# Low parts of the first 64 expert slabs moved from GpSimd to VectorE, between the pieces of a routing whose index recovery is packed in 16 bits

**Trace summary.** One profiled execution on the slowest core, in us unless ns is written; L12 is line 12 of the kernel. 1 busy time (PEld: TensorE's weight loads), 2 busy tenths in 40 slices (PEclk: granted clock), 3 DMA queues, 4 the chain that ended last, 5 costly groups with the idle time before them and its releaser, 6 DMA issues.

```text
span 4431.8 us, 84335 instructions
## 1 busy us (share of the span) xinstructions
PE 4116.9 (93%) x27816; PEld 3609.1 (81%) x27816; DVE 3217.4 (73%) x4953; ACT 1798.7 (41%) x2579; POOL 2273.4 (51%) x1744
## 2 busy tenths in 40 slices
PE   8999999899889999889998999988999999998899
PEld 7788997678779999667776999966777799997677
DVE  5267499985467499996567657999655375699975
ACT  5243433344443434334443433333444343333344
POOL 1048667840327866880222686688200058668830
PEclk9599999999999999999999999999999699999999
DMA  5044444445424544445531444444554144444454
GB/s 195 29 153 156 161 161 148 141 161 192 154 93 155 169 153 160 141 139 185 175 129 58 162 165 155 162 140 140 176 180 152 44 162 165 156 163 143 139 171 170
DMA packets 180301, 659.57 MB, mean 149 GB/s; under 512 B 20039, under 2 KB 20039, under 8 KB 179680
## 3 DMA queue, kind: packets, MB, share of 16 engines
q1 hardware_dynamic: 179552, 653.87, 43.5%
q0 software_dynamic: 640, 4.29, 0.3%
HBM read 657.03 MB, written 1.05 MB: 148 GB/s over the span
## 4 chain that ended last, share of the span: by engine, by line
PE 70%; DVE 12%; POOL 8%; issue 7%; ACT 2%; DVEq 1%; POOLq 0%; ACTq 0%
PE ps L1136 22%; PE ps L1138 21%; PE ps L1137 21%; DVE lo L693 4%; DVE oh L1030 4%; POOL lo L427 3%; POOL ohg L444 3%; DVE oh L1032 2%; ACT hi L469 2%; PE ps L1410 1%; POOL xlo L437 1%; PE ps L1279 1%; PE ps L1271 1%; PE ps L1399 1%; DVE big L923 1%
## 5 line engine op out<-in xcount | busy, mean ns | idle before, releaser
L469 ACT CAST hi<-raw 128x1024 fp32r<-128x1024 f32 x1243 | 1273.1, 1050 | 1109.7 <-PE ps L1138 1060.7
L693 DVE TENSOR_TENSOR lo<-raw,hi 128x1024 fp32r<-128x1024 f32 x967 | 1326.8, 1372 | 540.5 <-PE ps L1138 530.6
L1136 PE MATMUL ps<-xhi,hi 128*128 128x256 f32 x4632 | 1348.6, 291 | 57.4 <-POOL lo L427 54.4
L1137 PE MATMUL ps<-xlo,hi 128*128 128x256 f32 x4632 | 1319.1, 285 | 0.0
L1138 PE MATMUL ps<-xhi,lo 128*128 128x256 f32 x4632 | 1317.8, 284 | 0.0
L444 POOL TENSOR_TENSOR ohg<-oh,gate 128x256 f16<-128x256 f16 x1024 | 1098.8, 1094 | 424.0 <-DVE oh L1032 424.0
L1136 PE MATMUL ps<-hi,xhi 128*128 128x512 f32 x2656 | 1066.9, 402 | 147.1 <-POOL xlo L437 120.0
L1138 PE MATMUL ps<-hi,xlo 128*128 128x512 f32 x2656 | 1037.1, 390 | 0.0
L1137 PE MATMUL ps<-lo,xhi 128*128 128x512 f32 x2656 | 1036.9, 390 | 0.0
L1136 PEld LDWEIGHTS ps<-xhi,hi 128*128 128x128 f32 x4632 | 895.9, 193 | 72.0 <-POOL lo L427 63.4
L1137 PEld LDWEIGHTS ps<-xlo,hi 128*128 128x128 f32 x4632 | 897.7, 194 | 0.0
(11 more groups left out here) (198 smaller groups left out, 2824.3 us busy)
## 6 DMA issues: line engine op xcount, KB each, us to landing
raw<-in_stream SPq DMA_DIRECT2D x1243, 512.0 KB, 3.2
big<-in_sk POOLq DMA_DIRECT2D x4, 1024.0 KB, 7.8
resid<-in_x SPq DMA_DIRECT2D x2, 512.0 KB, 3.8
out<-resid SPq DMA_DIRECT2D x1, 1024.0 KB, 4.0
prm<-in_prm POOLq DMA_DIRECT2D x1, 59.0 KB, 5.2
big<-in_wup POOLq DMA_DIRECT2D x1, 34.0 KB, 7.6
```

Of the source, the lines that this page charges most:

```text
L469: nc.scalar.copy(hi[:, base % HI, :], raw[:, k, :]).then_inc(s_hi, 1)
L693: nc.vector.tensor_tensor(lo[:, base % LO, :], raw[:, base % RAW, :], hi[:, base % HI, :], ALU.subtract).then_inc(s_lo, 1)
L1136: nc.tensor.matmul(out_, lh, rh, start=start, stop=False)
L1137: nc.tensor.matmul(out_, lh, rl, start=False, stop=False)
```

**Starting point.**

- time, median of 3: 4432.65 us
- span of the profiled execution: 4431.8 us
- TensorE matmul, busy: 4116.9 us (93%)
- VectorE, busy: 3217.4 us (73%)
- GpSimd, busy: 2273.4 us (51%)
- `lo` on GpSimd in the first half of `u` (L427), x256 in loops: 682.0 us, mean 2671 ns
- candidates' sum (L981), 2048 fp32 elements, x8: 18.2 us, mean 2278 ns
- recovery: product with the index (L1006), x16: 69.6 us, mean 4348 ns
- recovery: sum over 16 (L1008), x16: 36.6 us, mean 2286 ns
- key scores on TensorE (L1399), one block of tokens, in the chain: 3.57 to 3.84 us

**Reference program.**

```python
q = (xt @ w_q).reshape(N, 8, 2, 128)                     # w_q is 1024 x 2048
s = jnp.einsum('nhpd,hpkd->nhpk', q, sub_keys)           # 8 heads x 2 sides x 128 keys
s_top, i_top = lax.top_k(s, 16)
cand = s_top[:, :, 0, :, None] + s_top[:, :, 1, None, :]           # 16 x 16 per head
cand_idx = i_top[:, :, 0, :, None] * 128 + i_top[:, :, 1, None, :]
best, pos = lax.top_k(cand, 16)
experts = jnp.take_along_axis(cand_idx, pos, axis=-1)    # "index recovery": pos -> the two key indices
gates = jax.nn.softmax(best, axis=-1)
h = gelu(einsum('tpkd,td->tpk', u[experts], x)); y = einsum('tpk,tpkd->td', gates * h, v[experts])
```

**Patch.** GpSimd no longer makes `lo` in the first half of `u`. VectorE makes it, one slab after every 1600 ns of routing by a count that is written into the program (`spend` with a nominal duration after each instruction or group). The recovery keeps its three steps, with fp16 operands and results, laid out so that the innermost dimension is contiguous, and the sum over 16 becomes four additions that halve the width. One small constant (`iap`) is made at the start.

```diff
+ROUTE_SHARE = 1600
+        iap = sb("iap", [P, TOPK, 2], F16)
+        EQH = B(O_EQ, 1024).bitcast(F16)
-                n0 = L["u"]
-                pool.wait_ge(s_lo, n0)
-                with pool.Fori(0, HALF // 4) as i:
-                    for s in range(4):
-                        n = i * 4 + (n0 + s)
-                        pool.wait_ge(s_hi, n + 1)
-                        pool.wait_ge(s_used, n - LO + 1)
-                        nc.gpsimd.tensor_tensor(lo[:, (n0 + s) % LO, :], raw[:, (n0 + s) % RAW, :],
-                                                hi[:, (n0 + s) % HI, :], ALU.subtract).then_inc(s_lo, 1)
...
                 for c in batch:
                     mark(nc.vector.max(val[:, c, 0:8], src(c)))
+                    spend(ns)
...
-                mark(nc.vector.tensor_copy(IDF, IDX.bitcast(U32)))
+                ix = IDX.bitcast(U32).rearrange("p (h s) k -> p s k h", s=2)
+                for side in range(2):
+                    mark(nc.vector.tensor_copy(IDF[:, side], ix[:, side]))
+                spend(600)
...
                 for side in range(2):
-                    link(nc.vector.tensor_tensor(eq, PAF[:, side, :].unsqueeze(2).broadcast_to([P, P, TOPK]),
-                                                 iota[:, 0:TOPK].unsqueeze(1).broadcast_to([P, P, TOPK]), ALU.is_equal))
-                    e4 = EQ.rearrange("p (h k a) -> p h k a", h=PH, a=TOPK)
-                    link(nc.vector.tensor_tensor(e4, e4, ix[:, :, side, :].unsqueeze(2).broadcast_to([P, PH, TOPK, TOPK]),
+                    mark(nc.vector.tensor_copy(PAF[:, side], pab[:, side]))
+                join()
+                spend(400)
+                for side in range(2):
+                    link(nc.vector.tensor_tensor(
+                        EQH.rearrange("p (a c b) -> p a c b", a=TOPK, b=2),
+                        PAF[:, side].rearrange("p k h -> p (k h)").rearrange("p (c b) -> p c b", b=2).unsqueeze(1)
+                        .broadcast_to([P, TOPK, P // 2, 2]),
+                        iap[:].unsqueeze(2).broadcast_to([P, TOPK, P // 2, 2]), ALU.is_equal))
+                    spend(1150)
+                    e3 = EQH.rearrange("p (a k h) -> p a k h", a=TOPK, h=PH)
+                    link(nc.vector.tensor_tensor(e3, e3, IDF[:, side].unsqueeze(2).broadcast_to([P, TOPK, TOPK, PH]),
                                                  ALU.mult))
-                    link(nc.vector.tensor_reduce(ROUT[tt][:, side, :], eq, AX.X, ALU.add))
+                    spend(1150)
+                    for w in (1024, 512, 256):
+                        link(nc.vector.tensor_tensor(EQH[:, 0:w], EQH[:, 0:w], EQH[:, w:2 * w], ALU.add))
+                        spend(70 + w // 2)
+                    k2 = EQH[:, 0:256].rearrange("p (a k h) -> p a k h", a=2, h=PH)
+                    link(nc.vector.tensor_tensor(ROUT[tt][:, side, :].rearrange("p (h k) -> p k h", k=TOPK),
+                                                 k2[:, 0], k2[:, 1], ALU.add))
+                    spend(210)
...
+                fed, owed = [L["u"]], [0]
+
+                def feed():
+                    split_slab(fed[0], fed[0])
+                    fed[0] += 1
+
+                def spend(ns):
+                    owed[0] += ns
+                    while owed[0] >= ROUTE_SHARE and fed[0] <= L["u"] + HALF:
+                        owed[0] -= ROUTE_SHARE
+                        feed()
+
+                feed()
+                feed()
                 for tt in range(TT):
-                    route(L, tt)
+                    route(L, tt, spend)
+                while fed[0] < L["u"] + EXP_AT + 2:
+                    feed()
                 for tt in range(TT):
                     gate(L, tt)
+                while fed[0] <= L["u"] + HALF:
+                    feed()
...
-                dve.wait_ge(s_lo, L["u"] + HALF + 1)
```

More of the change, by code:

```diff
@@ L249, in build @@
         IDX = B(O_RS + 256, 256).rearrange("p (c k) -> p c k", k=TOPK)
-        IDF = B(O_RS + 512, 256).rearrange("p (c k) -> p c k", k=TOPK)
+        IDF = B(O_RS + 512, 128).bitcast(F16).rearrange("p (s k h) -> p s k h", s=2, h=PH)
         BESTS = [B(O_RS + o, 128).rearrange("p (h k) -> p h k", k=TOPK) for o in (768, 2320)]
@@ L253, in build @@
         PAB = B(O_RS + 1024, 256).rearrange("p (s c) -> p s c", s=2)
-        PAF = B(O_RS + 1280, 256).rearrange("p (s c) -> p s c", s=2)
+        PAF = B(O_RS + 1280, 128).bitcast(F16).rearrange("p (s k h) -> p s k h", s=2, h=PH)
         ROUT = [B(O_RS + 1536 + 3 * P * t, 3 * P).rearrange("p (w c) -> p w c", w=3) for t in range(TT)]
@@ L323, in _ @@
             link(nc.gpsimd.tensor_copy(nur[:], BIG0))
+            link(nc.gpsimd.iota(BIG0[:, P:P + 2 * TOPK], pattern=[[1, TOPK], [0, 2]], base=0, channel_multiplier=0,
+                                allow_small_or_imprecise_dtypes=True))
+            link(nc.gpsimd.tensor_copy(iap[:].rearrange("p a b -> p (a b)"), BIG0[:, P:P + 2 * TOPK]))
             link(nc.gpsimd.memset(maskb[:], 0.0))
@@ L954, in linear_core, with top16 @@
                 transposed(tau, gain, LATE)
-            def top16(src, tmp, val, idx, batch):
+            def top16(src, tmp, val, idx, batch, ns, spend):
                 for c in batch:
                     mark(nc.vector.max(val[:, c, 0:8], src(c)))
+                    spend(ns)
                 join()
@@ L962, in top16 @@
                     mark(nc.vector.max_index(idx[:, c, 0:8].bitcast(U32), val[:, c, 0:8], src(c)))
+                    spend(ns + 70)
                     mark(nc.vector.match_replace(tmp(c), val[:, c, 0:8], src(c), NEG))
+                    spend(ns + 70)
                 join()
@@ L969, in top16, with route @@
                     mark(nc.vector.max_index(idx[:, c, 8:16].bitcast(U32), val[:, c, 8:16], tmp(c)))
-            def route(L, tt):
+                    spend(ns + 70)
+            def route(L, tt, spend):
                 l, BEST = L["l"], BESTS[tt]
@@ L975, in route @@
                     top16(lambda c: ps[:, c // 4, (c % 4) * NK:(c % 4 + 1) * NK], lambda c: TMP[:, c, :],
-                          VAL, IDX, range(4 * b, 4 * b + 4))
+                          VAL, IDX, range(4 * b, 4 * b + 4), 210, spend)
                 join()
-                mark(nc.vector.tensor_copy(IDF, IDX.bitcast(U32)))
+                ix = IDX.bitcast(U32).rearrange("p (h s) k -> p s k h", s=2)
+                for side in range(2):
+                    mark(nc.vector.tensor_copy(IDF[:, side], ix[:, side]))
+                spend(600)
                 v = VAL.rearrange("p (h s) k -> p h s k", s=2)
@@ L983, in route @@
                                         ALU.add).then_inc(s_rt, 1)
+                spend(2200)
                 dve.wait_ge(s_rt, TT * l + tt + 1)
@@ L987, in route @@
                 for b in range(2):
-                    top16(lambda c: ch[:, c, :], lambda c: eh[:, c, :], BEST, POS, range(4 * b, 4 * b + 4))
+                    top16(lambda c: ch[:, c, :], lambda c: eh[:, c, :], BEST, POS, range(4 * b, 4 * b + 4), 340, spend)
                 join()
@@ L998, in route @@
                                         ALU.subtract).then_inc(s_ge, 1)
-                link(nc.vector.tensor_copy(PAF, PAB.bitcast(U32)))
-                ix = IDF.rearrange("p (h s) k -> p h s k", s=2)
-                eq = EQ.rearrange("p (c a) -> p c a", a=TOPK)
+                spend(700)
+                pab = PAB.bitcast(U32).rearrange("p s (h k) -> p s k h", h=PH)
                 for side in range(2):
-                    link(nc.vector.tensor_tensor(eq, PAF[:, side, :].unsqueeze(2).broadcast_to([P, P, TOPK]),
-                                                 iota[:, 0:TOPK].unsqueeze(1).broadcast_to([P, P, TOPK]), ALU.is_equal))
-                    e4 = EQ.rearrange("p (h k a) -> p h k a", h=PH, a=TOPK)
-                    link(nc.vector.tensor_tensor(e4, e4, ix[:, :, side, :].unsqueeze(2).broadcast_to([P, PH, TOPK, TOPK]),
-                                                 ALU.mult))
-                    link(nc.vector.tensor_reduce(ROUT[tt][:, side, :], eq, AX.X, ALU.add))
+                    mark(nc.vector.tensor_copy(PAF[:, side], pab[:, side]))
```

**Outcome.** The kernel now needs 1.4% less time.

The changed kernel takes 4372.94 us (median of four runs, 4372.5 to 4374.3), the kernel before beside it 4433.32 us (4430.83 to 4434.08): 60.4 us less, a ratio of 0.9864 with a 95% interval of 0.985 to 0.9878. The profiled execution spans 4372.5 us.

A forecast was written before the change was run, and what follows sets the result against it. The prediction took TensorE to set the pace in the first half of u, held up by GpSimd's lo, with VectorE's added work just fitting. 4432.65 - 59 (54 + 5) + 8 = 4382 us, 8 times in 10 between 4366 and 4408.

The forecast's parts named there:

- TensorE sets the pace, and GpSimd is on its path for 13.6 us a layer, 54 us in all: First half of u: TensorE waits for GpSimd's lo 13.6 us a layer; the change takes off 54 us in four layers.
- VectorE can take 65 subtractions, by a narrow margin: First half of u: routing 97 us plus subtractions 74 to 89 make 171 to 186 us of VectorE work in TensorE's 189.
- The late slab at the end of the half ends 1 us sooner, 5 us in all, on top of the 54: End of the first half of u: a shorter subtraction ends the late slab about 1 us sooner; 5 us taken off.
- 2 us a layer are given back where two buffers don't cover a long piece of routing: First half of u: long routing instructions outlast two buffers, costing about 2 us a layer, 8 us in the sum.
- Slower if the 16-bit instructions keep 2.1 ns an element: Recovery on VectorE: no 16-bit gain, VectorE needs over 200 us, 4445 us; slower by over 0.2% had chance 0.06.

**Why the prediction was right, and where it was sized wrongly.**

**The main cause.** The change took 60.4 us off because it ended a contest between two engines. In the rows of this case GpSimd's subtraction `lo = raw - hi` and VectorE's long instructions with two inputs in SBUF run one after the other and not together, and the kernel before ran both in the stage where TensorE needs a slab every 2.84 us. TensorE waited 13.6 us for GpSimd in the first layer's half of `u`; after the change it waits 1.1 us. In these rows of the kernel before (start, length, engine) one sees the turns:

```profile
329.30 4.38 DVE L1003 TENSOR_TENSOR big<-big,iota 128x2048 f32<-128x2048 f32 x1
333.70 4.34 DVE L1006 TENSOR_TENSOR big<-big 128x2048 f32<-128x2048 f32 x1
338.08 2.29 DVE L1008 TENSOR_REDUCE big<-big 128x128 f32<-128x2048 f32 x1
...
328.97 2.56 POOL L427 TENSOR_TENSOR lo<-raw,hi 128x1024 fp32r<-128x1024 f32 x1 [0.54 <-PE ps L1138]
331.84 4.05 POOL L427 TENSOR_TENSOR lo<-raw,hi 128x1024 fp32r<-128x1024 f32 x1 [0.32 <-PE ps L1138]
```

GpSimd's subtraction ends at 331.53. VectorE's equality, begun at 329.30, ends 2.15 us after that, at 333.68: half of its 4.38 us is waiting. GpSimd's next subtraction begins at 331.84, gets its turn at 333.68 and ends 2.2 us later at 335.89; the product, begun at 333.70, ends 2.15 us after that again. One turn of each is some 4.4 us where TensorE wants 2.84. The Trainium skill, "SBUF — State Buffer", section "Who interferes with whom", states that a VectorE instruction with two SBUF inputs and a GpSimd instruction that reads SBUF exclude each other for the whole instruction, and that `tensor_reduce` never takes part. The trace agrees in both: the sum over 16 beside them keeps its 2.29 us.

**How much of the outcome each part carries.** The change took 60.4 us off, and the first half of `u` fell from 209.6 to 193.7 us in every layer. With the packed recovery alone, `lo` left on GpSimd, the kernel was 26.3 us faster; with the move to VectorE alone, the recovery left in fp32, 31.6 us. The sum of these, 57.9, is close to the 60.4 of both, but little can be read from that: the move alone brings two falls of the clock inside every layer's half, together 3.4 us of TensorE's time in the first, which neither the other kernel nor the full change has there. They take away the same conflict from two sides: packing shortens VectorE's turns, moving removes GpSimd's. With the recovery left out and everything else as before the kernel was 49.0 us faster, and TensorE's waits fell from 13.6 to 4.6 us. So 9.0 us of them lay in the recovery; the candidates' sum has 1.4 us in each of the two blocks, and the last 1.8 us are the gap at the end of the half, where VectorE is idle. Both parts are needed for the whole: after the move alone TensorE still waited 5.8 us in the first layer's half, now for VectorE, whose three fp32 steps of 2.28 us with a subtraction of 1.23 us between them pass 2.84 us a slab.

**Where the 15.9 us of a half come from** (first layer). Waits of TensorE for `lo`: 13.6 less 1.1, 12.5 us. Fewer stops of TensorE, 3 in place of 11: in the chain the first matmul after a stop takes 0.39 us where others take 0.12, so 8 x 0.27 = 2.2 us. The granted clock: before, it fell to 0.50 behind the gap at the end of the half, in all four layers, 1.7 us of TensorE's time in the first; after the change that gap is 0.6 in place of 1.75 us and the clock stays at 1.00 there. (A second fall, behind the next gap of TensorE just past the half, is in both kernels: 0.50 from 504 to 506 us before, from 488 to 490 us after.) Together 16.4 us, with 15.9 measured. The same three terms fit the others: the packed recovery alone gives 5.5 + 0 + 1.7 = 7.2 us (7.1 measured), leaving the recovery out 9.0 + 2.2 + 1.7 = 12.9 (12.7 measured), and the last five slabs alone on VectorE 1.2 + 0 + 1.7 = 2.9 (2.5 measured). For the move alone there are 5 stops and two new falls of the clock: 7.8 + 1.6 + 1.7 - 3.4 = 7.7 us (7.6 measured).

**The steps of the prediction.**

- *TensorE sets the pace, and GpSimd is on its path for 13.6 us a layer, 54 us in all.* Right: these waits (54.4 us in the four layers) are gone after the change.
- *VectorE can take 65 subtractions, by a narrow margin.* Right: where it routes it is busy 19.2 to 19.8 of each 20 us, and TensorE is never slowed for long. From 287 to 481 us it is busy 171.5 us, the low end of the 171 to 186 that were forecast. A subtraction measured 1.23 us; the sum had used 1.14 and 1.37. A block's recovery measured 8.5 us, against 7.2 by the program's own count. The Trainium skill, "VectorE: DVE Perf Modes", section "The perf-mode tier table", gives `tensor_tensor` over 2048 elements out of SBUF 1224 ns in bf16 and 2293 ns in fp32. The trace agrees: 1225 ns for the equality in fp16, and 2292 ns for the one in fp32 beside an idle GpSimd.
- *The late slab at the end of the half ends 1 us sooner, 5 us in all, on top of the 54.* This counts one gap twice. TensorE's wait there, 1.8 us, is the longest of the eleven that make up the 13.6 us, so the 54 us had already taken it off. What the end of the half had to give besides its wait was the clock, at which the prediction did not look: with only the last five slabs moved to VectorE the wait fell by 1.2 us a layer, and the clock, which no longer fell, gave 1.7 us more, 10.5 us in all with both.
- *2 us a layer are given back where two buffers don't cover a long piece of routing.* Measured: 1.1 us of waits for VectorE a layer, and 0.6 of it is what is left of the gap at the end of the half.
- *Slower if the 16-bit instructions keep 2.1 ns an element.* This took the 4.38 us of the equality for the instruction's own rate. It never was: the fp32 equality took 2.29 us once GpSimd was idle. Even with the fp32 recovery the moved kernel takes 4400.86 us and is not slower.

The predicted 4382 us is 9 us above the 4372.94 measured, and it is that near in part by luck. Of the 51 us that it took off, 5 were counted twice, and the 4.3 us that came back outside the four halves were not foreseen. Against these stand 8.8 us for the stops (4 x 2.2) and 6.8 us for the clock (4 x 1.7), both put at nothing, and 3.6 us given back too much. By this count it is 61 us.

**What stays open.** Of the 63.6 us that the four halves lost, 4.3 us are not in the span. About 0.7 us go at the start, where two more GpSimd instructions stand ahead of the first norm and TensorE's first matmul moves from 8.11 to 8.79 us. The first key scores are another 0.6 us later. The remaining 3 us lie in the stretches between the first and the second half (1.8 us) and between the third and the fourth (1.4 us), less 0.2 elsewhere. The clock goes the same way: TensorE's busy time times the missing share of its clock, added up over every 1 us of these stretches, is 8.6 us before and 9.8 after in the first of them, 52.0 and 53.7 in the second. The size does not match everywhere (ahead of the first half this sum grows by 2.0 us where 1.3 went), no run tests it, and why the clock is low for longer there was not found.

**What to carry to other kernels.**

When an elementwise instruction lasts twice its usual time in a profile, compare its start with the end of the instruction that runs on the other of VectorE and GpSimd: a constant excess, whatever the length, was a wait for a turn here. In a stage where both work out of SBUF on two inputs, giving all of that work to VectorE can be cheaper than sharing it, if it is placed between the other pieces at the rate at which the slabs are used. Price a gap on TensorE by the clock behind it as well as by its own length.

**What the runs showed of the hardware that was not expected.**

- Two-input instructions of 16 bits exclude GpSimd's subtraction as fp32 ones do: additions of 0.68 and 0.43 us became 2.77 and 2.52 us beside it.
- Some short instructions with a single input wait as well. In the kernel before, a cast of 128x256 elements begins at 307.73 us, while a subtraction of GpSimd runs from 307.13 to 309.54, and ends 0.15 us after it; its mean is 1919 ns in the kernel before and 295 ns where GpSimd is idle. The first row is of the kernel before, the second of the kernel with the move alone:

```profile
L978 DVE CAST big<-big 128x256 f32<-128x256 uint32 x8 | 15.4, 1919 | 0.3
L975 DVE CAST big<-big 128x256 f32<-128x256 uint32 x8 | 2.4, 295 | 0.3
```

- The wait for a turn stands inside the recorded duration on both engines, so the busy shares of the kernel before contain waiting: 2.1 of 4.38 us of the equality, up to 2.0 of 4.43 us of GpSimd's subtraction.
- A gap of the same length on TensorE does not always cost the clock. The kernel before has 1.75 us without a matmul at the end of the half and then a clock of 0.50, in all four layers. With the packed recovery alone the wait is as long (1.7 us) and the clock stays at 1.00; so it does with the recovery left out (1.8 us). What else differs was not found.
